# A head's gated recurrence in a one-core Trainium2 backbone step: order of the gates, exponentials, tanhs and roots

## The chip, the core and the metric

The kernel runs on one core of one Trainium2 chip, as one program. A core has a matrix engine (TensorE, PE in the profile; its weight loads are PEld), a vector engine (VectorE, DVE), a scalar engine for activation functions (ScalarE, ACT), GpSimd (POOL) and a queue engine (SyncE, SP). Each takes its own instructions in order, and they wait for each other by semaphores. Matmul results land in PSUM, here eight banks of 512 fp32 numbers per partition; everything else stands in SBUF. The metric is the device time of one execution in microseconds; lower is better. Before: 1744.16 us, the median of 3 runs (1743.37 to 1745.74).

## The reference

One layer for 256 context and 1024 latent tokens of width 1024, in fp32: an adaLN-modulated norm, one input projection, two token mixers in parallel (HGRN2 with 4 heads, and a gated linear recurrence, RG-LRU, of 512 channels in two directions), an output projection, a squared-ReLU MLP and a final norm. The change touches the RG-LRU of a head's 128 channels, for each direction:

```python
r = sigmoid(block_diag(x, wa, ba))
i = sigmoid(block_diag(x, wx, bx))
log_a = -LRU_C * r * softplus(-lam)
a = exp(log_a)
u = sqrt(-expm1(2.0 * log_a)) * (i * x)
h = scan(h[t] = a[t] * h[t-1] + u[t])          # u[0] also gets a[0] * h0
lru_out = (h_f + flip(h_b)) * gelu(lg)
```

Here x is the result of a short convolution over the projected rows lx, and lg is another projected row. The kernel takes -expm1(2 log_a) as (1 + a*a) * tanh(-log_a), which is the same number.

## The kernel before

**Projection.** The input projection has 32 blocks of 128 output channels, 8 for each of 4 heads. A block is three units: 256 context tokens, then twice 512 latent tokens. A unit is 8 times 3 matmuls (`exact_product`, L93: fp32 as a high and a low half each of weights and input, three products), so 24 matmuls into one PSUM bank. Units take banks 0 and 1 in turn. ACT copies a finished unit out of its bank into `mx_stage` (L1749), after the third unit it issues the store to the scratch tensor `proj`. PE may start unit u+2 only when the copy of unit u is done (`staged`). Behind the first unit's copy of a block ACT also makes the high half of the next weights (`in_hi`, L467) and DVE the low half (`in_lo`, L470).

**Turns and steps.** `turns` (L1548) writes the program of every engine. A turn is the 24 units of one head's projection. In each unit u every engine first does its part of the projection (`project`), then one step of the mixer of the head before (`mix`): step u + 4 of head h - 1, and in the last four units steps 0 to 3 of head h. So S_GATES = 15 stands at u = 11. Heads 0 to 2 are mixed beside projection units of the next turn; heads 0 and 1 in a hardware loop, head 2 in a copy of its own. The last head's steps stand beside `out`: the early units of the output projection, 24 units of 18 matmuls, which use banks 0 and 1 as well, but there DVE empties the bank by adding it to x (L2272). A step has one or two of these units; DVE adds them ahead of its mixer part. One of three units also needs the next output weights split (`out_hi` on ACT, `out_lo` on DVE, L2265). After the last of them come the late units, which need the recurrence's result split into `late_hi` and `late_lo` (L2313).

**The recurrence of a head.** Banks 3 to 7 go round through all other matmuls of the mixer (class `Banks`); a matmul waits until the bank's last use has been read. In steps 15 to 18 PE does one gate of one direction, three matmuls over 256, 512 and 512 tokens (L2053), and ACT takes their sigmoids into `r[d]` or `ig[d]` (L1829). ACT's exponential writes the decay `dec` from `r[d]`, tanh overwrites `r[d]`, Square makes `sq` from `dec` (steps 16 and 19). DVE multiplies `ig` by the convolved input xc (L2243) and makes (sq + 1) * r (L2247); ACT takes its root in place (L1847, steps 17 and 20); DVE multiplies `ig` by it (L2181) and scans (L2186, 256 and 1024 tokens). There is one `dec` and one `sq`, so the second direction's exponential waits for the first direction's scans. Step 21 has the Gelu of lg and the last two products on DVE. Where two activations in a row need different tables, an ACT_TABLE_LOAD stands between them; nobody writes it by hand. In `project`, ACT also takes the sigmoids of the forget gates `f` at u = 14 and the SiLUs of gate and queries at u = 18.

**Late weights.** In the last head, step S_LATE_WEIGHTS = 18 splits the weights of the late units (L1875, L2303).

Of the kernel before, what the change touches and what calls it, by code (L numbers as in the profile page):

```python
# [17 lines left out]

# [476 lines left out]
S_GATES = 15  # L495
# [9 lines left out]
S_LATE_WEIGHTS = S_GATES + 3  # L505
# [952 lines left out]
def projections_and_mixers(nc, g, a):  # L1458
# [4 lines left out]
    with ctx:  # L1463
# [27 lines left out]
        dec, sq = buf("dec", row, at_row(11)), buf("sq", row, at_row(12))  # L1491
# [215 lines left out]
        def _(act):  # L1707
# [67 lines left out]
            def mix(h, step):  # L1775
# [48 lines left out]
                if S_GATES <= step < S_GATES + 4:  # L1824
                    d, ax = divmod(step - S_GATES, 2)
                    for n, (t0, tn) in enumerate(TOK_BLOCKS):
# [4 lines left out]
                if step in (S_GATES + 1, S_GATES + 4):  # L1831
                    d = (step - S_GATES) // 4

                    if d:
                        act.wait_ge(scanned, h * 7 + 2)
                    for n in range(3):
                        bk.wait_read(act, h, ("lru", d, 0, n))
                    nc.scalar.activation(dec[:, :], r[d][:, :], ACT.Exp, scale=head_vecs[:, 7 + d:8 + d]
                                         ).then_inc(lru_exp, 1)
                    act.wait_ge(lru_exp, h * 6 + 3 * d + 1)  # L1840
                    nc.scalar.activation(r[d][:, :], r[d][:, :], ACT.Tanh, scale=head_vecs[:, 5 + d:6 + d]
                                         ).then_inc(lru_exp, 1)
                    nc.scalar.activation(sq[:, :], dec[:, :], ACT.Square).then_inc(lru_exp, 1)
                if step in (S_GATES + 2, S_GATES + 5):
                    d = (step - S_GATES - 2) // 3
                    act.wait_ge(gap_ready, h * 2 + d + 1)
                    nc.scalar.activation(sq[:, :], sq[:, :], ACT.Sqrt).then_inc(gap_root, 1)  # L1847
                if step == S_GATES + 6:
                    act.wait_ge(tile_in[T_LG], h * 16 + 16)
                    nc.scalar.activation(lg[:, :], lg[:, :], ACT.Gelu_apprx_tanh).then_inc(lg_ready, 1)  # L1850
# [35 lines left out]
        def _(pe):  # L1886
# [71 lines left out]
            def mix(h, step):  # L1958
# [87 lines left out]
                if S_GATES <= step < S_GATES + 4:  # L2046
                    d, ax = divmod(step - S_GATES, 2)
                    pe.wait_ge(conv, h * CONV_N + CONV_N)
                    pe.wait_ge(lru_w_in, h * 64 + 64)
                    for n, (t0, tn) in enumerate(TOK_BLOCKS):  # L2050
# [29 lines left out]
        def _(dve):  # L2080
# [97 lines left out]
            def scan(h, d):  # L2178
                dve.wait_ge(gap_root, h * 2 + d + 1)
                dve.wait_ge(ix_ready, h * 2 + d + 1)  # L2180
                nc.vector.tensor_tensor(ig[d][:, :], ig[d][:, :], sq[:, :], ALU.mult).then_inc(u_ready, 1)  # L2181
# [306 lines left out]
```

## Time and profile before

| | |
|---|---|
| median of 3 runs | 1744.16 us |
| the profiled execution's own time | 1742.99 us |
| its span, first to last instruction | 1741.2 us |
| mean granted TensorE clock | 0.974 |
| PE, DVE, ACT busy | 95%, 54%, 38% of the span |
| HBM traffic | 119 GB/s over the span |

The profile is of one execution. Busy time is the time in which an engine has an instruction in flight; for PE these overlap, so the start of one matmul to the start of the next is the time it costs. "Idle before" names what ended the pause of an engine ahead of an instruction. The granted clock is TensorE's, as a share of 2.4 GHz: 1.00 or 0.50.

### The profile page before, as it was taken

The numbers are of one execution on the slowest core, as the hardware profiler recorded it, in microseconds if no ns is written. First come the engines' busy times: TensorE is split into PE (matmuls) and PEld (weight loads), VectorE is DVE, ScalarE is ACT, GpSimd is POOL, SyncE is SP. The second block draws the span as 40 slices with busy tenths as digits, with TensorE's granted clock in tenths as the row PEclk, the third lists the DMA queues.
The fourth block names the chain that finished last, engine by engine and source line by source line (L and its number), as shares of the span: only waits on it lengthen the run. The fifth ranks groups of instructions, "written<-read, shape, count | busy, mean of one in ns | idle before, by whom it ended". The sixth has DMA issues, their size and how long they took to land.

```text
span 1741.2 us, 31055 instructions
## 1 busy us (share of the span) xinstructions
PE 1659.5 (95%) x13092; PEld 1399.6 (80%) x13092; DVE 942.0 (54%) x1358; ACT 665.7 (38%) x970; POOL 0.2 (0%) x4
## 2 busy tenths in 40 slices
PE   6999999889989998699999999999999999999997
PEld 5787787778777876587688888888878888888886
DVE  7514533643364446646686665666575444444436
ACT  4432327332733282317474444444442220122103
POOL 0000000000000000000000000000000000000000
PEclk8999999999999999699999999999999999999999
DMA  9553324332433253520052222222372220122102
GB/s 375 210 178 112 117 82 169 111 117 82 169 111 117 82 195 123 225 64 25 25 194 92 89 96 108 91 84 96 124 287 109 109 109 34 75 109 109 55 1 121
DMA packets 63422, 208.20 MB, mean 120 GB/s; under 512 B 8912, under 2 KB 17616, under 8 KB 62928
## 3 DMA queue, kind: packets, MB, share of 16 engines
q1 hardware_dynamic: 58272, 185.35, 29.8%
q10 hardware_dynamic: 5040, 21.22, 3.0%
q8 instruction: 90, 1.47, 0.3%
q14 instruction: 20, 0.16, 0.0%
HBM read 144.40 MB, written 62.13 MB: 119 GB/s over the span
## 4 chain that ended last, share of the span: by engine, by line
PE 49%; DVE 1%; DMA 1%; ACT 0%; issue 0%; SPq 0%; DVEq 0%
PE bank L95 16%; PE bank L96 16%; PE bank L97 16%; DMA hid_raw<-hidden 0%; PE bank L1304 0%; DVE hid_lo L1113 0%; PE bank L746 0%; DMA hidden<-c 0%; DVE x L1375 0%; DVE y_tok L1403 0%; DVE down_lo L1119 0%; DVE c L925 0%; DVE c L927 0%; PE bank L859 0%; SPq L1089 0%
## 5 line engine op out<-in xcount | busy, mean ns | idle before, releaser
L95 PE MATMUL bank<-hid_hi,down_lo 128*128 128x512 f32 (+1 forms) x768 | 273.3, 356 | 3.3 <-DVE x L1375 1.7
L96 PE MATMUL bank<-hid_lo,down_hi 128*128 128x512 f32 (+1 forms) x768 | 272.4, 355 | 0.0
L97 PE MATMUL bank<-hid_hi,down_hi 128*128 128x512 f32 (+1 forms) x768 | 271.6, 354 | 0.0
L1375 DVE SCALAR_TENSOR_TENSOR x<-bank,mod,x 128x512 f32<-128x512 f32 (+1 forms) x216 | 142.1, 660 | 222.4 <-PE bank L97 222.3
L95 PE MATMUL bank<-h_lat_hi,in_lo 128*128 128x512 f32 x512 | 210.0, 410 | 5.0 <-DVE h_lat_lo L401 5.0
L96 PE MATMUL bank<-h_lat_lo,in_hi 128*128 128x512 f32 x512 | 201.9, 394 | 0.0
L97 PE MATMUL bank<-h_lat_hi,in_hi 128*128 128x512 f32 x512 | 201.8, 394 | 0.0
L95 PEld LDWEIGHTS bank<-hid_hi,down_lo 128*128 128x128 f32 x768 | 145.2, 189 | 25.9 <-DVE x L1375 3.0
L97 PEld LDWEIGHTS bank<-hid_hi,down_hi 128*128 128x128 f32 x768 | 145.0, 189 | 20.5
L96 PEld LDWEIGHTS bank<-hid_lo,down_hi 128*128 128x128 f32 x768 | 145.2, 189 | 19.8
L1102 ACT ACTIVATE hid_hi<-hid_raw 128x1280 fp32r<-128x1280 f32 x32 | 40.7, 1274 | 299.7 <-DMA hid_raw<-hidden 299.7
L1749 ACT ACTIVATE mx_stage<-bank,mx_bias 128x512 f32<-128x512 f32 (+1 forms) x96 | 58.6, 615 | 233.9 <-PE bank L97 232.8
L470 DVE TENSOR_TENSOR in_lo<-in_raw,in_hi 128x1024 fp32r<-128x1024 f32 x32 | 39.2, 1225 | 168.9 <-ACT in_hi L467 168.8
L95 PEld LDWEIGHTS bank<-h_lat_hi,in_lo 128*128 128x128 f32 x512 | 97.8, 191 | 26.7 <-DVE h_lat_lo L401 5.2
L97 PEld LDWEIGHTS bank<-h_lat_hi,in_hi 128*128 128x128 f32 x512 | 97.6, 191 | 21.4
L96 PEld LDWEIGHTS bank<-h_lat_lo,in_hi 128*128 128x128 f32 x512 | 98.0, 191 | 19.9 <-issue 1.4
L95 PE MATMUL bank<-h_ctx_hi,in_lo 128*128 128x258 f32 x256 | 80.8, 316 | 7.7 <-issue 6.5
L95 PE MATMUL bank<-h_lat_hi,up_lo 128*128 128x512 f32 x212 | 83.2, 392 | 0.0
L96 PE MATMUL bank<-h_lat_lo,up_hi 128*128 128x512 f32 x212 | 82.6, 390 | 0.0
L97 PE MATMUL bank<-h_lat_hi,up_hi 128*128 128x512 f32 x212 | 82.5, 389 | 0.0
L955 ACT ACTIVATE c<-c,cond_silu 128x512 f32<-128x512 f32 x64 | 46.3, 723 | 83.7 <-DVE c L927 83.3
L97 PE MATMUL bank<-h_ctx_hi,in_hi 128*128 128x258 f32 x256 | 74.3, 290 | 0.0
(258 smaller groups left out, 3271.1 us busy)
## 6 DMA issues: line engine op xcount, KB each, us to landing
proj<-mx_stage ACTq DMA_DIRECT2D x32, 640.0 KB, 6.0
hid_raw<-hidden SPq DMA_DIRECT2D x32, 640.0 KB, 7.4
in_raw<-in_w_in SPq DMA_DIRECT2D x32, 512.0 KB, 6.7
mx_ada_raw<-in_w_ada_rest SPq DMA_DIRECT2D x32, 512.0 KB, 4.8
up_raw<-in_w_ff SPq DMA_DIRECT2D x32, 512.0 KB, 4.3
hidden<-c SPq DMA_DIRECT2D x64, 256.0 KB, 2.0
down_raw<-in_w_ff SPq DMA_DIRECT2D x32, 512.0 KB, 7.3
x<-x_scratch SPq DMA_DIRECT2D x9, 640.0 KB, 6.7
```

Source lines behind the costliest of these rows:

```text
L95: nc.tensor.matmul(out, w_lo, x_hi, start=start, stop=False)
L96: nc.tensor.matmul(out, w_hi, x_lo, start=False, stop=False)
L97: return nc.tensor.matmul(out, w_hi, x_hi, start=False, stop=stop)
L470: nc.vector.tensor_tensor(ring.lo[:, s, :], ring.raw[:, s, :], ring.hi[:, s, :].bitcast(F32), ALU.subtract).then_inc(ring.lo_ready[s], 1)
L955: self.nc.scalar.activation(self.c[n][:, :], self.c[n][:, :], ACT.Relu, bias=self.bias[:, 2 * q + s, 1:2]).then_inc(self.relu[n], 1)
L1102: self.nc.scalar.activation(self.hid[slot][2][:, :], self.hid[slot][0][:, :], ACT.Copy).then_inc(self.hid_hi_ready, 1)
L1375: nc.vector.scalar_tensor_tensor(xs, self.unit_bank(u)[:, 0:tn], g.m(40 + m, int(b > 0)), xs, ALU.mult, ALU.add).then_inc(self.unit_added[ ...
L1749: nc.scalar.activation(stage[:, s, t0:t0 + n], bank[:, 0:n], ACT.Identity, bias=bias[:, s, c:c + 1]).then_inc(staged[s], 1)
```

## The change

All four gates of a head are done in two steps: PE does both gates of direction 0 in step 15 and both of direction 1 in step 16, and ACT their sigmoids. Both directions' exponentials, tanhs and squares stand in step 17, both roots in step 18, the Gelu in step 19. The root is taken in `r[d]` instead of `sq`, so that `sq` can be used again: the second Square waits for DVE's first product (`gap_ready`). The second direction has a decay of its own, `dec[1]`, in the row of lx, and the exponential's wait for the first scans goes. DVE's products follow: `ig` times xc in steps 16 and 17, both (sq + 1) * r in step 17, the scans in steps 18 and 19, the last products in step 20. The split of the late weights moves to step 21.

```diff
-S_LATE_WEIGHTS = S_GATES + 3
+S_LATE_WEIGHTS = S_GATES + 6
...
-        dec, sq = buf("dec", row, at_row(11)), buf("sq", row, at_row(12))
+        dec, sq = [buf("dec0", row, at_row(11)), buf("dec1", row, at_row(13))], buf("sq", row, at_row(12))
...
-                if S_GATES <= step < S_GATES + 4:
-                    d, ax = divmod(step - S_GATES, 2)
-                    for n, (t0, tn) in enumerate(TOK_BLOCKS):
+                if step in (S_GATES, S_GATES + 1):
+                    d = step - S_GATES
+                    for ax, n in product(range(2), range(3)):
+                        t0, tn = TOK_BLOCKS[n]
                         name = ("lru", d, ax, n)
                         bk.wait_full(act, h, name)
...
-                if step in (S_GATES + 1, S_GATES + 4):
-                    d = (step - S_GATES) // 4
-
-                    if d:
-                        act.wait_ge(scanned, h * 7 + 2)
-                    for n in range(3):
-                        bk.wait_read(act, h, ("lru", d, 0, n))
-                    nc.scalar.activation(dec[:, :], r[d][:, :], ACT.Exp, scale=head_vecs[:, 7 + d:8 + d]
-                                         ).then_inc(lru_exp, 1)
-                    act.wait_ge(lru_exp, h * 6 + 3 * d + 1)
-                    nc.scalar.activation(r[d][:, :], r[d][:, :], ACT.Tanh, scale=head_vecs[:, 5 + d:6 + d]
-                                         ).then_inc(lru_exp, 1)
-                    nc.scalar.activation(sq[:, :], dec[:, :], ACT.Square).then_inc(lru_exp, 1)
-                if step in (S_GATES + 2, S_GATES + 5):
-                    d = (step - S_GATES - 2) // 3
-                    act.wait_ge(gap_ready, h * 2 + d + 1)
-                    nc.scalar.activation(sq[:, :], sq[:, :], ACT.Sqrt).then_inc(gap_root, 1)
-                if step == S_GATES + 6:
+                if step == S_GATES + 2:
+                    for d in range(DIRS):
+
+                        for n in range(3):
+                            bk.wait_read(act, h, ("lru", d, 0, n))
+                        nc.scalar.activation(dec[d][:, :], r[d][:, :], ACT.Exp, scale=head_vecs[:, 7 + d:8 + d]
+                                             ).then_inc(lru_exp, 1)
+                        act.wait_ge(lru_exp, h * 6 + 3 * d + 1)
+                        nc.scalar.activation(r[d][:, :], r[d][:, :], ACT.Tanh, scale=head_vecs[:, 5 + d:6 + d]
+                                             ).then_inc(lru_exp, 1)
+                        if d:
+                            act.wait_ge(gap_ready, h * 2 + 1)
+                        nc.scalar.activation(sq[:, :], dec[d][:, :], ACT.Square).then_inc(lru_exp, 1)
+                if step == S_GATES + 3:
+                    for d in range(DIRS):
+                        act.wait_ge(gap_ready, h * 2 + d + 1)
+                        nc.scalar.activation(r[d][:, :], r[d][:, :], ACT.Sqrt).then_inc(gap_root, 1)
+                if step == S_GATES + 4:
                     act.wait_ge(tile_in[T_LG], h * 16 + 16)
...
-                if S_GATES <= step < S_GATES + 4:
-                    d, ax = divmod(step - S_GATES, 2)
+                if step in (S_GATES, S_GATES + 1):
+                    d = step - S_GATES
                     pe.wait_ge(conv, h * CONV_N + CONV_N)
                     pe.wait_ge(lru_w_in, h * 64 + 64)
-                    for n, (t0, tn) in enumerate(TOK_BLOCKS):
+                    for ax, n in product(range(2), range(3)):
+                        t0, tn = TOK_BLOCKS[n]
                         name = ("lru", d, ax, n)
...
-                nc.vector.tensor_tensor(ig[d][:, :], ig[d][:, :], sq[:, :], ALU.mult).then_inc(u_ready, 1)
+                nc.vector.tensor_tensor(ig[d][:, :], ig[d][:, :], r[d][:, :], ALU.mult).then_inc(u_ready, 1)
...
-                    nc.vector.tensor_tensor_scan(view(r[d]), view(dec), view(ig[d]),
+                    nc.vector.tensor_tensor_scan(view(r[d]), view(dec[d]), view(ig[d]),
...
-                if step in (S_GATES + 1, S_GATES + 3):
-                    d = (step - S_GATES) // 2
+                if step in (S_GATES + 1, S_GATES + 2):
+                    d = step - S_GATES - 1
                     for n in range(3):
                         bk.wait_read(dve, h, ("lru", d, 1, n))
                     nc.vector.tensor_tensor(ig[d][:, :], ig[d][:, :], xc[:, :], ALU.mult).then_inc(ix_ready, 1)
-                if step in (S_GATES + 1, S_GATES + 4):
-                    d = (step - S_GATES) // 4
-                    dve.wait_ge(lru_exp, h * 6 + 3 * d + 3)
-                    nc.vector.scalar_tensor_tensor(sq[:, :], sq[:, :], 1.0, r[d][:, :], ALU.add, ALU.mult
-                                                   ).then_inc(gap_ready, 1)
                 if step == S_GATES + 2:
+                    for d in range(DIRS):
+                        dve.wait_ge(lru_exp, h * 6 + 3 * d + 3)
+                        nc.vector.scalar_tensor_tensor(r[d][:, :], sq[:, :], 1.0, r[d][:, :], ALU.add, ALU.mult
+                                                       ).then_inc(gap_ready, 1)
+                if step == S_GATES + 3:
                     scan(h, 0)
-                if step == S_GATES + 5:
+                if step == S_GATES + 4:
                     scan(h, 1)
...
-                if step == S_GATES + 6:
+                if step == S_GATES + 5:
                     dve.wait_ge(scanned, h * 7 + 6)
```

How the instructions move is seen best on ACT, in the copy for head 2, from the copy of unit u13 (the first `mx_stage` row) to that of u15 (the last). `mx_r_510` and `mx_r_511` are `r[0]` and `r[1]`, `mx_ig_512` and `mx_ig_513` are `ig[0]` and `ig[1]`, `mx_f` the forget gates. Before:

```order
L1749 ACTIVATE mx_stage<-bank,mx_bias 128x512
L1829 ACT_TABLE_LOAD
L1829 ACTIVATE mx_r_511<-bank,mx_head_vecs 128x256
L1829 ACTIVATE mx_r_511<-bank,mx_head_vecs 128x512 x2
L1847 ACT_TABLE_LOAD
L1847 ACTIVATE mx_sq<-mx_sq 128x1280
L1749 ACTIVATE mx_stage<-bank,mx_bias 128x512
L1753 DMA proj<-mx_stage 128x1280
L1767 ACT_TABLE_LOAD
L1767 ACTIVATE mx_f_493<-mx_f_493 128x1280
L1767 ACTIVATE mx_f_494<-mx_f_494 128x1280
L1829 ACTIVATE mx_ig_513<-bank,mx_head_vecs 128x256
```

The same engine and place after, from the copy of u13 to that of u14:

```order
L1750 ACTIVATE mx_stage<-bank,mx_bias 128x512
L1838 ACT_TABLE_LOAD
L1838 ACTIVATE mx_dec_514<-mx_r_510,mx_head_vecs 128x1280
L1841 ACTIVATE mx_r_510<-mx_r_510,mx_head_vecs 128x1280
L1845 ACTIVATE mx_sq<-mx_dec_514 128x1280
L1838 ACTIVATE mx_dec_515<-mx_r_511,mx_head_vecs 128x1280
L1841 ACTIVATE mx_r_511<-mx_r_511,mx_head_vecs 128x1280
L1845 ACTIVATE mx_sq<-mx_dec_515 128x1280
L1750 ACTIVATE mx_stage<-bank,mx_bias 128x512
```

And after, from the store behind u14 to the copy of u15:

```order
L1754 DMA proj<-mx_stage 128x1280
L1768 ACT_TABLE_LOAD
L1768 ACTIVATE mx_f_493<-mx_f_493 128x1280
L1768 ACTIVATE mx_f_494<-mx_f_494 128x1280
L1849 ACT_TABLE_LOAD
L1849 ACTIVATE mx_r_510<-mx_r_510 128x1280
L1849 ACTIVATE mx_r_511<-mx_r_511 128x1280
L1747 ACTIVATE mx_bias<-bank 128x2
L1750 ACTIVATE mx_stage<-bank,mx_bias 128x256
```

The sigmoids of the gates went ahead of the copy of u13; the six activations of both directions stand between the copies of u13 and u14, and both roots with a table load between those of u14 and u15.

On DVE, in the last head, `x<-bank` are the adds that empty the early units' banks. Before, from the first product with xc to the first scan's product:

```order
L2243 TENSOR_TENSOR mx_ig_512<-mx_ig_512,mx_xc 128x1280
L2247 SCALAR_TENSOR_TENSOR mx_sq<-mx_sq,mx_r_510 128x1280
L2272 SCALAR_TENSOR_TENSOR x<-bank,mod,x 128x512 x2
L2181 TENSOR_TENSOR mx_ig_512<-mx_ig_512,mx_sq 128x1280
L2186 SCALAR_TENSOR_TENSOR mx_r_510<-mx_dec,mx_ig_512 128x256
```

After, the same place:

```order
L2246 TENSOR_TENSOR mx_ig_512<-mx_ig_512,mx_xc 128x1280
L2275 SCALAR_TENSOR_TENSOR x<-bank,mod,x 128x512 x2
L2246 TENSOR_TENSOR mx_ig_513<-mx_ig_513,mx_xc 128x1280
L2250 SCALAR_TENSOR_TENSOR mx_r_510<-mx_sq,mx_r_510 128x1280
L2250 SCALAR_TENSOR_TENSOR mx_r_511<-mx_sq,mx_r_511 128x1280
L2268 TENSOR_TENSOR mx_out_lo<-mx_out_raw,mx_out_hi 128x1024
L2275 SCALAR_TENSOR_TENSOR x<-bank,mod,x 128x256
L2184 TENSOR_TENSOR mx_ig_512<-mx_ig_512,mx_r_510 128x1280
```

Both products that wait for ACT's squares now stand behind the adds of u13 and u14 and ahead of the split of the next output weights and the add of u15.

## Rows read from the trace of the kernel before

**Rows 1.** The page's first section: busy us (share of span) xinstructions.
```profile
PE 1659.5 (95%) x13092; PEld 1399.6 (80%) x13092; DVE 942.0 (54%) x1358; ACT 665.7 (38%) x970; POOL 0.2 (0%) x4
```

**Rows 2.** Table by stretches: length, busy PE, PEld, DVE, ACT, POOL; clock, DMA share, GB/s.
```profile
260.00:320.00 60.00, 60.00 (x459) 46.69 (x458) 27.43 (x24) 44.53 (x51) 0.00 (x0) 1.00 0.48 164
```

**Rows 3.** Timeline of PE: start, duration, instruction; turn 1, u11 to u18.
```profile
265.86 2.42 PE L2053 MATMUL bank<-mx_xc,mx_lru_w 128*128 128x256 f32 x6
267.71 0.68 PE L95 MATMUL bank<-h_ctx_hi,in_lo 128*128 128x258 f32 x1
...
270.99 2.31 PE L2053 MATMUL bank<-mx_xc,mx_lru_w 128*128 128x256 f32 x6
272.74 0.79 PE L95 MATMUL bank<-h_lat_hi,in_lo 128*128 128x512 f32 x1
...
278.62 2.31 PE L2053 MATMUL bank<-mx_xc,mx_lru_w 128*128 128x256 f32 x6
...
288.72 0.68 PE L95 MATMUL bank<-h_ctx_hi,in_lo 128*128 128x258 f32 x1
...
302.97 0.61 PE L106 MATMUL bank<-mx_ada_raw,cond_silu 128*2 128x256 f32 x8
303.51 0.39 PE L95 MATMUL bank<-h_ctx_hi,in_lo 128*128 128x258 f32 x1
```

**Rows 4.** Timeline of ACT in the same turn.
```profile
268.02 1.64 ACT L1829 ACTIVATE mx_r<-bank,mx_head_vecs 128x256 f32<-128x256 f32 x3
...
275.65 1.37 ACT L1838 ACTIVATE mx_dec<-mx_r,mx_head_vecs 128x1280 f32<-128x1280 f32 x1
...
278.32 1.25 ACT L1843 ACTIVATE mx_sq<-mx_dec 128x1280 f32<-128x1280 f32 x1
279.48 0.67 ACT L1749 ACTIVATE mx_stage<-bank,mx_bias 128x512 f32<-128x512 f32 x1
...
284.40 1.27 ACT L1847 ACTIVATE mx_sq<-mx_sq 128x1280 f32<-128x1280 f32 x1
286.43 0.69 ACT L1749 ACTIVATE mx_stage<-bank,mx_bias 128x512 f32<-128x512 f32 x1 [0.76 <-PE bank L97]
...
287.72 1.28 ACT L1767 ACT_TABLE_LOAD   x1 [0.60 <-ACT mx_stage L1749]
289.01 2.44 ACT L1767 ACTIVATE mx_f<-mx_f 128x1280 f32<-128x1280 f32 x2
...
292.85 0.18 ACT L1746 ACTIVATE mx_bias<-bank 128x2 f32<-128x2 f32 x1
293.06 0.48 ACT L1749 ACTIVATE mx_stage<-bank,mx_bias 128x256 f32<-128x256 f32 x1
```

**Rows 5.** Waits of PE, whole span: us in total, times, longest.
```profile
PE bank L1937 <- issue: 22.1, 7, 4.5
...
PE bank L95 <- PEq L1463: 3.9, 1, 3.9
...
PE bank L95 <- DVE x L2272: 1.0, 1, 1.0
```

**Rows 6.** Table by stretches, behind the pause at the block change near 838 us.
```profile
838.10:841.50 3.40, 3.03 (x10) 2.77 (x11) 0.48 (x1) 0.00 (x0) 0.00 (x0) 0.50 0.55 186
```

**Rows 7.** Timeline of DVE, last head.
```profile
805.41 2.33 DVE L2186 TENSOR_TENSOR_SCAN mx_r<-mx_dec,vecs_sb,mx_ig 128x1024 f32<-128x1024 f32 x1
807.65 1.20 DVE L2265 TENSOR_TENSOR mx_out_lo<-mx_out_raw,mx_out_hi 128x1024 fp32r<-128x1024 f32 x1
808.77 0.48 DVE L2272 SCALAR_TENSOR_TENSOR x<-bank,mod,x 128x256 f32<-128x256 f32 x1
...
814.38 1.48 DVE L2247 SCALAR_TENSOR_TENSOR mx_sq<-mx_sq,mx_r 128x1280 f32<-128x1280 f32 x1
...
834.61 0.75 DVE L2272 SCALAR_TENSOR_TENSOR x<-bank,mod,x 128x512 f32<-128x512 f32 x1 [3.33 <-PE bank L97]
835.27 1.48 DVE L2313 TENSOR_TENSOR mx_late_lo<-mx_lg,mx_late_hi 128x1280 fp32r<-128x1280 f32 x1
```

More of the change, by code:

```diff
@@ L17 @@
 from contextlib import ExitStack
+from itertools import product
 F32 = mybir.dt.float32
```

## The prediction

> **What bounds the kernel now.** The page's first section comes first: PE (TensorE's matmuls) is busy 95% of the span, ACT (ScalarE) 38% and DVE (VectorE) 54% [rows 1]. An average says nothing of a stage, so the table by stretches is next: from 260 to 320 us, the stretch of one turn in which a head's recurrence runs, PE is busy 60.00 of 60.00 us at granted clock 1.00 [rows 2]. What the recurrence does on ACT and DVE is hidden there behind the projection units on PE, and nothing can be gained from PE while its matmuls stay the same. So the only question is whether PE keeps its cover. Between a unit and the next but one on PE stands an ACT instruction: units alternate between two PSUM banks (PSUM holds the matmuls' results), and PE may begin unit u+2 only when ACT has copied unit u out of its bank (the stage copy, L1749). ACT takes its instructions in order, so every run of ACT work put between two stage copies must be shorter than the PE work that covers it. The timelines of PE and ACT in that stretch give both lengths.
>
> **PE's terms.** Unit numbers are u of the turn; step S_GATES is u11. [rows 3] A group of three gate matmuls takes 267.71 - 265.86 = 1.85 us after the modulation rows, 272.74 - 270.99 = 1.75 after a unit. A 256-token unit after gates takes 270.99 - 267.71 = 3.28, a 512-token unit after gates 278.62 - 272.74 = 5.88. Units u15 to u17, one of 256 and two of 512, take 302.97 - 288.72 = 14.25; less 3.28 and halved, a 512 unit with no gates ahead takes 5.48, so gates cost 0.40 at the first matmul behind them, and a 256 unit without them takes 2.88. Modulation: 303.51 - 302.97 = 0.54.
>
> **PE after the change.** Six gates follow u11 and six follow u12, instead of three after each of u11 to u14. From 265.86: 1.85 + 1.75 gates, 3.28 for u12, 2 x 1.75 gates, 5.88 for u13, 5.48 for u14, 0.54: u15 starts at 288.14, 0.58 earlier than at 288.72, because two restarts at 0.40 go. The gates' banks: five rotate, so the sixth gate matmul waits for ACT's first sigmoid. That ends at about 268.5 (the group of three starts at 268.02 and takes 1.64) [rows 4]; PE comes to its sixth after about 3.0 of its 3.6 us, at 268.8. I cost this at nothing; the cover is 0.3 us, and if it is gone, some tenths per head are lost.
>
> **ACT after the change.** u13 leaves PE at 282.12, and the stage copy of u13 follows (0.67 us). Behind it now stand, without a stage copy between them, one table load (287.72 to 289.01, 1.29), exp and tanh (275.65 to 278.32, 2.67), square (278.32 to 279.48, 1.16), and exp, tanh, square once more, 3.83 [rows 4]. The second square also waits for VectorE's first product, 1.48 us [rows 7], which fits beside the second exp and tanh: this wait costs nothing. u14's stage copy so starts at 282.12 + 0.67 + 1.29 + 3.83 + 3.83 = 291.74 and ends at 292.41. u16 needs that bank, and PE is ready for u16 at 288.14 + 2.88 = 291.02. **First stall: 1.39 us.** u16 runs from 292.41 to 297.89.
>
> Behind u14's stage copy stand the store and the table load (286.43 to 287.72, 1.29), 1.29 for the load, the two sigmoids of the forget gates (2.44), then the new place of both roots: a table load (1.29) and two roots, of 1.27 each alone, taken as 2.44 like the sigmoid pair; then bias (292.85 to 293.06, 0.21) and the stage copy of u15, 0.48. That is 291.74 + 1.29 + 1.29 + 2.44 + 1.29 + 2.44 + 0.21 + 0.48 = 301.18. u17 needs u15's bank; PE is ready at 297.89. **Second stall: 3.29 us.** Then 5.48 + 0.54: u18 starts at 307.20 instead of 303.51, **3.69 us later per head**. After that the run ahead of u16's copy is one load and the Gelu, under 3 us against 6 of PE, and nothing waits. The weights that u18 needs are split in time: high half on ACT by 302.4, low half on VectorE behind the first scan, by about 305.5. Three heads go this way: 11.1 us.
>
> **Edits at nothing.** The second decay's row is that of lx, the convolution's input, last read before u11; the next head's load of lx already waits for the stored tile, which comes after both scans. The second exponential's wait for the first scan goes, and nothing comes of it, since VectorE's order is not what ACT runs against here. SP's queue keeps its order. Matmuls, activations and VectorE operations keep their number and shapes, so only waits and table loads differ.
>
> **The clock.** The trace has one long pause of PE in a stream of full-width matmuls: 3.9 us idle at 838 us [rows 5], and the granted clock stood at 0.50 (1.2 GHz) from 838.1 to 841.5 [rows 6]. No row shows a pause of the second stall's size, 3.29; it is nearer to 3.9 than to none, so I take one fall per head: 3.4 us at half speed, 1.7 lost, 5.1 in three heads. Ends: 0 (the clock stays) and two falls per head, 10.2. The first stall I take to cost no clock.
>
> **The last head** runs beside the early output units, where VectorE empties PE's two banks. A unit has 18 matmuls instead of 24: 4.11 us for 512 tokens, 2.16 for 256. VectorE's adds for u13 and u14 now stand ahead of ix1 and both gap products, and out_lo and u15's add behind them. Counted from the end of u14: add 0.75, ix1 1.48, gap 1.48, ACT's square 1.25, second gap 1.48, out_lo 1.20, add 0.48 [rows 4, 7]: 8.1 us, against 2.16 + 4.11 = 6.3 until PE wants u17: 1.8 stalled. u18 waits for u16's add behind scan 0 (root ready at about 8.6, product 1.5, scans 2.9, add 0.75: 13.75, against 8.1 + 4.11 = 12.2): 1.5. u20 waits for u18's add behind scan 1 and out_lo: about 0.9. Together 4.3; the 1.0 wait for the adds of before [rows 5] goes, and two restarts of 0.40: **+2.5**. Bounds: 0 to 5, since I placed adds and roots. The late weights' split moves three steps later on both engines; it is not needed before the last early unit and costs nothing. The tail gains nothing from an earlier recurrence: late_lo starts at 835.27, directly behind the add of the last early unit (834.61, 0.75) [rows 7], which stays ahead of it.
>
> **Table loads.** Three fewer per head in the first three heads and four in the last: 13 x 1.29 = 16.8 us of ACT time [rows 4], all beside a full PE, so off the path: zero. What it would make of the time if it were on the path is bounded by the third rival. The Trainium skill (ScalarE: Activation LUTs, "Table sets: the hidden batching unit") advises to batch calls by table set, all exps and then all roots, and by it this change is good; with its price of about 2.66 us for a switch the ACT time freed would be 35 us by estimate.
>
> **Sum.** 11.1 + 5.1 + 2.5 = 18.7 us on 1742.99, the profiled execution's own time (span 1741.2), gives 1761.7. The median of the runs shown, 1744.16, lies 1.2 above that execution, so I forecast **1762**.
>
> **Rivals.**
> 1. *Stalls without the clock.* PE stalls as worked out, but the clock stays at full speed: 13.6 us, 1757. For it: 3.29 is under 3.9. Against: only 0.6 under.
> 2. *More stalls.* The first stall and those of the last head lower the clock too, or gates wait for banks: about 4 more falls at 1.7 and 0.5 per head, 8 us, 1770. The price of a fall is bounded by one row only.
> 3. *Faster: ACT's shorter list carries over to PE.* (The Trainium skill's rule on table sets, named above, would have it so.) Two restarts fewer in four heads, 3.2 us, and the wait of 1.0 goes: 1744.2 - 4.2 = 1740. It decides for this if ACT's run between the copies of u13 and u14 stays below about 8.2 us and the next below about 6; by rows they are 9.6 and 9.0 from start to start.
> 4. *Absorbed.* The delay is taken back in PE's waits at the head's scores (L1937, 22.1 us over 7 waits) [rows 5]: 2.5 is left, 1746.7, or nothing if the last head's term is 0. Against: those waits end by "issue", no other engine, so they begin later with PE.
>
> **Chances.** Forecast 0.47, first rival 0.22, second 0.18, absorbed 0.09, faster 0.04. About 0.2% (3.5 us) is what a measurement of this kernel tells from no change. Slower holds the first three (0.87) and a little of absorbed (0.02): 0.89; the same gets 0.07, faster 0.04. The range leaves out faster, absorbed and the upper half of the second rival: 1750 to 1771.
>
> **What would show it.** In the profile after: u16 and u17 of three turns have a gap in front of them, ended by the stage copy (L1750), some 1.4 and 3.3 us; PE is busy about 55 of 60 us where it was 60.00; the granted clock falls once in these stretches; ACT's table loads are 13 fewer and its busy time some 17 us less. I am wrong if PE's waits name no stage copy there, if the two runs on ACT are shorter than 9.6 and 9.0 us, or if u18 starts less than 2 us late.

## The result and the profile after

The kernel after takes 1763.45 us (median of 4 runs, 1762.1 to 1764.53), the kernel before beside it 1743.78 us (4 runs); the ratio is 1.0108, 95% interval 1.0096 to 1.0121. That is slower by 19.7 us, and 1762 was forecast, with 1750 to 1771 as range. The profiled execution took 1764.53 us with a span of 1762.7. Executions in the slow state are left out of every time and ratio below: this is one of the twelve of experiment 2, 2759 us at a mean granted clock of 0.555.

The first rows are those that answer to [rows 1] and [rows 2]: the page's busy times (us, share, instructions), the stretch from 260 to 320 us (columns as in [rows 2]), and PE's waits in the whole span.

```profile
PE 1665.7 (94%) x13092; PEld 1401.8 (80%) x13092; DVE 941.4 (53%) x1358; ACT 648.7 (37%) x957; POOL 0.2 (0%) x4
```

```profile
260.00:320.00 60.00, 55.74 (x279) 42.92 (x278) 27.87 (x25) 38.28 (x47) 0.00 (x0) 0.97 0.42 146
```

```profile
PE bank L1939 <- issue: 23.3, 8, 4.6
PE bank L96 <- ACT mx_stage L1750: 13.6, 7, 2.9
...
PE bank L96 <- PEq L1464: 3.9, 1, 3.9
PE bank L96 <- DVE x L2275: 3.3, 3, 1.7
```

ACT is busy 17.0 us less and has 13 instructions fewer: the saved table loads, all real. The end came later all the same. PE, full from 260 to 320 before, now has 4.26 us without a matmul there. Its wait on the stage copy (L1750), one of 1.0 us in the whole span before, is now 13.6 us in seven waits; 4.3 of them lie in this stretch, and the longest, 2.9, is in front of u17. The wait at the scores (L1939, 23.3) is about what it was [rows 5]: nothing was taken back there.

Now the timeline of PE after, the two places in the same turn where PE stood idle (the bracket: idle time before, and what ended it):

```profile
295.10 0.50 PE L96 MATMUL bank<-h_lat_hi,in_lo 128*128 128x512 f32 x1 [1.37 <-ACT mx_stage L1750]
...
303.74 0.80 PE L96 MATMUL bank<-h_lat_hi,in_lo 128*128 128x512 f32 x1 [2.89 <-ACT mx_stage L1750]
```

And ACT beside it, from the copy of u13 (284.74) to that of u15 (303.21), which answers to [rows 4]:

```profile
284.74 0.69 ACT L1750 ACTIVATE mx_stage<-bank,mx_bias 128x512 f32<-128x512 f32 x1 [4.79 <-PE bank L98]
285.44 1.28 ACT L1838 ACT_TABLE_LOAD   x1
286.74 1.37 ACT L1838 ACTIVATE mx_dec<-mx_r,mx_head_vecs 128x1280 f32<-128x1280 f32 x1
...
293.22 1.25 ACT L1845 ACTIVATE mx_sq<-mx_dec 128x1280 f32<-128x1280 f32 x1
294.38 0.67 ACT L1750 ACTIVATE mx_stage<-bank,mx_bias 128x512 f32<-128x512 f32 x1
...
296.94 2.44 ACT L1768 ACTIVATE mx_f<-mx_f 128x1280 f32<-128x1280 f32 x2
299.40 1.28 ACT L1849 ACT_TABLE_LOAD   x1
300.69 2.43 ACT L1849 ACTIVATE mx_r<-mx_r 128x1280 f32<-128x1280 f32 x2
303.03 0.15 ACT L1747 ACTIVATE mx_bias<-bank 128x2 f32<-128x2 f32 x1
303.21 0.47 ACT L1750 ACTIVATE mx_stage<-bank,mx_bias 128x256 f32<-128x256 f32 x1
```

ACT has no pause here but one of 0.60 us, between the copy of u14 and the next table load; it is late. Copy to copy it takes 9.64 us (u13 to u14) and 8.83 (u14 to u15), where the forecast had 9.6 and 9.0. Each idle time of PE ends about half a microsecond to 0.7 after a copy starts.

Last, the three turns from their first gate matmul to their first score matmul, by stretches (length first, clock third from the end): before, then after.

```profile
265.86:317.93 52.07, 52.07 (x269) 40.43 (x266) 25.03 (x21) 43.73 (x51) 0.00 (x0) 1.00 0.54 187
440.81:492.88 52.07, 52.07 (x268) 40.43 (x265) 25.04 (x21) 43.74 (x51) 0.00 (x0) 1.00 0.54 187
610.02:662.09 52.07, 52.07 (x269) 40.43 (x266) 24.96 (x21) 43.84 (x51) 0.00 (x0) 1.00 0.56 190
```

```profile
267.46:325.74 58.28, 54.02 (x269) 41.48 (x266) 24.81 (x21) 39.81 (x48) 0.00 (x0) 0.97 0.48 167
448.78:508.46 59.68, 55.42 (x269) 42.46 (x266) 24.90 (x21) 39.80 (x48) 0.00 (x0) 0.94 0.46 163
625.26:683.58 58.32, 54.26 (x269) 41.57 (x266) 24.75 (x21) 39.88 (x48) 0.00 (x0) 0.97 0.49 169
```

This view makes the account. The turns grew by 6.21, 7.61 and 6.25 us, 20.1 together. The last head, from its first gates to the late stage, grew by 2.7, from 55.5 to 58.2. The rest of the span gives -1.2 in these two executions (1.6 more ahead of the first gates, 2.6 less between the turns, 0.2 less at the end), and 20.1 + 2.7 - 1.2 = 21.6 is the difference of the spans. In the turns the granted clock is not 1.00 any more; the low stretches themselves, one at the end of each second stall:

```profile
303.30:306.70 3.40, 2.96 (x7) 2.41 (x8) 3.37 (x4) 3.37 (x4) 0.00 (x0) 0.50 0.01 2
484.20:491.00 6.80, 5.94 (x14) 4.69 (x15) 6.76 (x7) 4.84 (x7) 0.00 (x0) 0.50 0.01 3
661.70:665.10 3.40, 3.40 (x10) 2.63 (x9) 3.40 (x4) 3.37 (x4) 0.00 (x0) 0.50 0.00 0
```

### The profile page after: what moved, and what is told of

Read it like the earlier page. It is cut to its first block, busy times and chain, and to the rows that moved or that the text cites. A ratio compares the mean times of both kernels' runs of the same rounds, so it can differ in the third digit from the quotient of the medians.

```text
span 1762.7 us, 31028 instructions
## 1 busy us (share of the span) xinstructions
PE 1665.7 (94%) x13092; PEld 1401.8 (80%) x13092; DVE 941.4 (53%) x1358; ACT 648.7 (37%) x957; POOL 0.2 (0%) x4
## 4 chain that ended last, share of the span: by engine, by line
PE 48%; DVE 1%; DMA 1%; ACT 0%; issue 0%; SPq 0%; DVEq 0%
PE bank L96 16%; PE bank L97 16%; PE bank L98 16%; DMA hid_raw<-hidden 0%; PE bank L1305 0%; DVE hid_lo L1114 0%; PE bank L747 0%; DVE x L1376 0%; DVE y_tok L1404 0%; DMA hidden<-c 0%; SPq L1090 0%; DVE down_lo L1120 0%; DVE c L926 0%; DVE c L928 0%; PE bank L860 0%
## 5 line engine op out<-in xcount | busy, mean ns | idle before, releaser
L1750 ACT ACTIVATE mx_stage<-bank,mx_bias 128x512 f32<-128x512 f32 (+1 forms) x96 | 58.6, 615 | 258.9 <-PE bank L98 257.9
L97 PE MATMUL bank<-h_ctx_lo,in_hi 128*128 128x258 f32 x256 | 74.1, 289 | 0.0
```

The source lines that it names most:

```text
L97: nc.tensor.matmul(out, w_hi, x_lo, start=False, stop=False)
L1750: nc.scalar.activation(stage[:, s, t0:t0 + n], bank[:, 0:n], ACT.Identity, bias=bias[:, s, c:c + 1]).then_inc(staged[s], 1)
```

## The experiments

Each experiment has the label of its run behind its name, and "run 2" is experiment 2. A chain is the exponential, tanh and square of one direction.

The theory (A): PE waits for stage copies that stand late in ACT's order, behind a longer run of activations, and the granted clock falls behind the longer of the two waits. The rivals: six gate products in a row cost PE itself (B); the loss sits elsewhere, in the last head or in VectorE's scans (C); the clock's falls cost nothing at the end. Ratios are to the kernel before on the same chip, with 95% intervals.

**1. The gates alone** (e1_gates_only). The kernel before with its loops over gates regrouped, on PE and ACT:

```
-if S_GATES <= step < S_GATES + 4:
-    d, ax = divmod(step - S_GATES, 2)
-    for n, (t0, tn) in enumerate(TOK_BLOCKS):
+if step in (S_GATES, S_GATES + 1):
+    d = step - S_GATES
+    for ax, n in product(range(2), range(3)):
```

> The kernel before with the gates alone regrouped: six gate products of a direction in one step and six in the next, sigmoids with them, while exponentials, roots, GELU, scans and stage copies keep their steps. Theory A (what costs is the run of ScalarE activations that stands between two stage copies): no such run is longer than before, so no stall of 1 us or more before the units of steps 17 and 18, and the time is that of before within 3 us, 1741 to 1747. Rival B (six gate products in a row cost TensorE: banks, or their changes of weights): the loss of the change or a good part of it is already here, 1752 or more; of B a weaker form is the change of weights alone, 0.9 us a head or 3.5 in all by the products' own 4.0 us a step after against about 3.6, 1747.

Measured: 1742.7 us, ratio 0.9996 (0.9986 to 1.0006). Its first turn, by stretches:

```profile
269.10:321.15 52.05, 52.05 (x269) 40.44 (x266) 24.89 (x21) 42.38 (x50) 0.00 (x0) 1.00 0.55 187
```

52.05 against 52.07, full and at full clock. B falls in both forms: bunched gates cost nothing, and they save nothing either.

**2. The copies between the chains** (e2_copies_between). The changed order in three heads, with two copies moved up on ACT. Gelu and the first scan are a step later, and the last head is as before; the roots stay in step 18, where the kernel after has them. From the edit on ACT:

```
+            def project(h, u, last):
+                if first(h) or u not in (14, 15):
+                    unit_copy(h, u, last)
...
+                    if at["exp"][d] == now:
+                        if d:
+                            between_chains(h, step)
...
+                        if d:
+                            behind_chains(h, step)
...
+            def between_chains(h, step):
+                if not is_last(h):
+                    unit_copy(h + 1, 14, False)
+
+            def behind_chains(h, step):
+                if not is_last(h):
+                    unit_copy(h + 1, 15, False)
```

> The changed order of gates, exponentials and roots in the first three heads, but the stage copy of unit 14 of the next head stands between the two exponential chains and that of unit 15 right behind them, so in front of the second direction's sigmoids; roots one step later (step 18), GELU in step 20, both scans in step 19; the last head in the order of before with its late weights where they were. ScalarE runs as many activations and as few table loads in these three heads as after. Theory A (copies late behind a run of activations): both stalls (1.4 and 3.1 us a head) go and with them the clock's falls, 1740 to 1746. Rival B (gates bunched on TensorE): the stalls' sum may go but 3 to 4 us stay, 1747 to 1750. Rival C (the loss sits in the VectorE or in the scans or elsewhere, not in the copies): 1755 or more.

Measured: 1744.83 us, ratio 1.0007 (0.9996 to 1.0018). ACT from the copy of u13 to that of u15, and the first turn by stretches:

```profile
282.20 0.69 ACT L1760 ACTIVATE mx_stage<-bank,mx_bias 128x512 f32<-128x512 f32 x1 [4.79 <-PE bank L108]
...
288.03 0.67 ACT L1760 ACTIVATE mx_stage<-bank,mx_bias 128x512 f32<-128x512 f32 x1
...
293.40 0.47 ACT L1760 ACTIVATE mx_stage<-bank,mx_bias 128x256 f32<-128x256 f32 x1
```

```profile
264.92:317.65 52.73, 52.31 (x268) 40.47 (x265) 25.00 (x21) 39.82 (x48) 0.00 (x0) 1.00 0.53 185
```

The run from copy to copy is 5.83 and 5.37 us, and the loss is gone, though the same three heads' activations are batched and the same nine table loads saved (ACT has 961 instructions, 970 before). C falls for the turns. The first turn is 0.66 longer than before, 0.42 of it a wait of PE for u16's copy, now behind the roots. Nine loads saved bought nothing measurable: ACT's time has no price here, its place has.

**3 and 4. The roots a step later**, in all heads (e3_roots_later), and in the first three alone with the last head as before (e7_roots_later_heads):

```
-                if step == S_GATES + 3:
+                if step == S_GATES + 4:
                     for d in range(DIRS):
                         act.wait_ge(gap_ready, h * 2 + d + 1)
...
-                if step == S_GATES + 4:
+                if step == S_GATES + 5:
                     act.wait_ge(tile_in[T_LG], h * 16 + 16)
...
-                if step == S_GATES + 3:
-                    scan(h, 0)
                 if step == S_GATES + 4:
+                    scan(h, 0)
                     scan(h, 1)
```

> The kernel after with both roots one step later (step 19), GELU and the second direction's scan in steps 20 and 19, in all heads. The second direction's sigmoids still stand before the copy of unit 15. Theory A: the roots' 4.9 us and their table load no longer stand between the copies of units 15 and 16, and the copy of 15 waits for the f sigmoids' alone: the second stall of 3.1 us goes and the falls of the clock with it (1.7, 3.4, 1.7 us lost), the first stall of 1.4 stays, about 1 us may come at a unit behind: 1747 to 1753. Rival (the first stall sets the rest too: what is taken from the second is lost at the next unit): 1758 or more.

Measured: 1759.29 us, ratio 1.0093 (1.0072 to 1.0115): outside what theory A was given, and inside what its rival was given. The trace tells the two apart. Each turn costs 1.63 more than before, as the theory has it with only the first stall left. But from the last head's gates to its late stage it takes 8.2 more than before, 5.6 more than after. Both scans of the last head now stand on VectorE ahead of adds that empty PE's banks; PE waits 5.1 us at one place (825.5 to 830.6), and the granted clock is at 0.50 from 828.7 to 835.5 us. PE's waits over the whole span show both: 6.8 us for VectorE's adds (L2274), and what is left of the stage copies.

```profile
PE bank L96 <- DVE x L2274: 6.8, 2, 5.1
...
PE bank L96 <- ACT mx_stage L1750: 5.1, 4, 1.4
```

The expectation had looked at the turns only. So the run was made again without that:

> The roots and the first scan one step later again (as in e3_roots_later), but in the first three heads alone; the last head is in the order of before. In e3 each turn cost 1.63 over before with one stall of 1.4 left and no fall of the clock, and the last head 8.2. Theory A (e3 missed because in the last head the late roots have no matmuls of a next head over them): 1743 + 3 x 1.6 = 1748, 1746 to 1751. Rival (the 16 us of e3 are in the turns too): 1755 or more.

Measured: 1747.76 us, ratio 1.0022 (1.0011 to 1.0032). Its first turn, by stretches:

```profile
263.09:316.79 53.70, 52.34 (x268) 40.51 (x265) 24.82 (x21) 39.70 (x48) 0.00 (x0) 1.00 0.51 182
```

1.63 a turn at clock 1.00: taking 3.7 us (a table load and two roots) from in front of u15's copy removes the second stall and the clock's fall; the first stall alone brings no fall.

**5. The last head in the order of before** (e4_last_head_old). The kernel after, with a table of steps that the loops on PE, ACT and VectorE read:

```
+def at_steps(h):
+    if is_last(h):
+        return dict(gate=lambda d, ax: 2 * d + ax, exp=(1, 4), root=(2, 5), gelu=6, ix=(1, 3), gap=(1, 4), scan=(2, 5), end=6)
+    return NEW
...
-S_LATE_WEIGHTS = S_GATES + 6
+S_LATE_WEIGHTS = S_GATES + 3
```

> The kernel after, with the last head alone in the order of before (gates a gate a step, its late weights loaded where they were). Theory A: the last head gave +2.7 us from its gates to the late stage's start by the two traces, so 1760.8, a ratio of 1.0098 to before in place of 1.0108. Rival (the last head's gates and late weights cost nothing or the gain is taken back in the late stage): 1763.5.

Measured: 1761.87 us, ratio 1.0098 (1.0082 to 1.0115). By the trace the last head's 2.7 us went to 0.0. By the times the difference to the kernel after has the expected size, but the two intervals overlap: it is the trace that shows this term.

**6. The first copy early, the second late** (e8_first_copy_early). As run 5, but u14's copy between the chains; u15's stays behind f sigmoids and roots.

```
+            def project(h, u, last):
+                if first(h) or u != 14:
+                    unit_copy(h, u, last)
...
+            def between_chains(h, step):
+                if not is_last(h):
+                    unit_copy(h + 1, 14, False)
+
+            def behind_chains(h, step):
+                pass
```

> The kernel with the changed order in three heads and the last head as before (e4_last_head_old, 1761.9), but the stage copy of unit 14 stands between the two exponential chains; that of unit 15 stays behind the second direction's sigmoids and both roots. Theory A1 (the copy of unit 15 sets unit 17 by itself, whatever unit 16 did): the first stall goes, and unit 17, reached 1.4 us earlier, waits 1.4 longer, 4.5 in place of 3.1; each turn takes what it took, 1760 to 1764 with the clock's falls no fewer. Theory A2 (two stalls that add up, as the forecast's sum had them): 1.4 a head less, 1757.7.

Measured: 1761.67 us, ratio 1.0112 (1.0092 to 1.0131). The idle time in front of u17, first turn:

```profile
300.56 0.69 PE L106 MATMUL bank<-h_lat_hi,in_lo 128*128 128x512 f32 x1 [4.76 <-ACT mx_stage L1760]
```

There is one wait of 4.76 in place of 1.37 and 2.89. The turns take 58.69, 58.42 and 58.51 us, as long as the first and third of run 5 (58.50 and 58.31; its second, 59.79, has a fall of the clock twice as long). A1 is right, and A2's 1757.7 lies below the interval: the two stalls are not two costs. The last late copy, u15's, sets u17, and what PE gained ahead of it is waited away.

**7. Two more table loads between the chains** (e6_two_loads_more), by a root of one element a partition, unused:

```
+if not d and not is_last(h):
+    nc.scalar.activation(tiny[:, :], g.eps[:, 0:1], ACT.Sqrt)
```

> The kernel after with one root of a single element a partition between the two chains of exponential, tanh and square, in the first three heads: two more table loads and one small activation, some 2.8 us more on ScalarE between the copies of units 13 and 14 in each turn, its result unused. Theory A (the run of activations between the copies lands on TensorE one to one): unit 16 waits 1.4 + 2.8 = 4.2 us, unit 17 3.1 still, 8.4 more in all and perhaps a fall or two of the clock (1.7 each): 1771 to 1777. Rival (ScalarE, busy 37% of the span, takes it up before the copies): 1763.5.

Measured: 1772.39 us, ratio 1.0169 (1.0152 to 1.0186): inside theory A's interval, far from the rival. The detail was different. In the first turn u16 waits 4.3 us, and no wait is listed for u17. PE's waits from 260 to 320 us, the stretch around u16's start, and u17 in the second turn:

```profile
PE bank L96 <- ACT mx_stage L1751: 4.3, 1, 4.3
```

```profile
295.90:302.70 6.80, 5.95 (x14) 4.69 (x15) 1.49 (x1) 6.16 (x7) 0.00 (x0) 0.50 0.47 173
```

```profile
489.39 0.50 PE L96 MATMUL bank<-h_lat_hi,in_lo 128*128 128x512 f32 x1 [1.54 <-ACT mx_stage L1751]
```

The clock fell already in the wait for u16 (which starts at 296.75), and u16 ran at 0.50 until 302.7, 2.1 us ahead of u15's copy (304.86). In the second turn the low stretch is 3.4 us instead of 6.8, and u17 waits 1.54 us. The turns are 59.85, 59.80 and 59.62 us all the same: half speed in front of a copy that is late anyway costs next to nothing here; it takes the place of the wait.

**8 to 11. Matmuls in the stalls.** 12 matmuls into a free bank in front of u17 (e5_filler, experiment 8, and again as e11_filler_again), 6 more in front of u16 (e9_both_filled), and the kernel after again beside the last two (e10_after_again). Results are unused.

```
+if step == S_GATES + 5 and not is_last(h):
+    filler(h)
...
+def filler(h):
+    name = ("lru", 1, 1, 2)
+    bk.wait_read(pe, h, name)
+    for kt in range(4):
+        exact_product(nc, g.bank[bk.bank(name)][:, 0:512], ring.hi[:, 1, kt * P:(kt + 1) * P],
+                      ring.lo[:, 1, kt * P:(kt + 1) * P], norm.moving(g.h_hi, kt, 2),
+                      norm.moving(g.h_lo, kt, 2), kt == 0, kt == 3)
```

> The kernel after with 12 extra matmuls of one bank (2.7 us of TensorE, result unused, a bank that is free there) in front of unit 17 in the first three turns: they stand in the second stall (2.85 to 3.05 us) and end before the copy of unit 15 frees the bank. Theory of the clock (an idle TensorE in the second stall is what lets the granted clock fall for 3.4, 6.8 and 3.4 us behind it, 1.7 + 3.4 + 1.7 lost): unit 17 starts when it did, the falls at 303, 484 and 661 us go: 1756.6. Rival 1 (the falls have another cause, or cost nothing): 1763.5. Rival 2 (TensorE is not waiting there and work adds up): 1771, 2.7 more a turn. If the first stall alone can bring a fall, one or two falls stay: 1758 to 1762.

Measured: 1761.05 us, ratio 1.0097 (1.0075 to 1.0118). By the trace the falls at 303, 484 and 661 us are gone, the three turns are at clock 1.00, and unit 17 waits no more. But only 2.4 of the 6.8 us came off by the median, so the time is not the theory's 1756.6. Four runs are too few for what the clock does elsewhere, so more were made:

> The kernel after once more, to be timed on the chip on which the two with filling matmuls are: 1762 to 1765, a ratio of 1.0108 to before.

> e5_filler once more (12 matmuls in the second stall of three turns), in more rounds and beside the kernel after. By e5's trace the three turns took 14.3 in place of 20.1 over before, 5.8 less, and some of it was given back between turns (+0.8, +1.7 by the steps). Theory of the clock: 3 to 6 less than the kernel after, 1758 to 1760. Rival (what the fall costs in the turn comes back whole elsewhere, so the clock's term isn't in the end time): no more than 1.5 less.

> The kernel after with 6 extra matmuls in the first stall (1.35 us in 1.4) and 12 in the second, results unused, in three turns: TensorE has no pause in the turns, and unit 17 still starts behind the copy of unit 15. Theory of the clock: no fall in the turns, so what e11 has or up to 1.5 less. Rival (the filled first stall is work that unit 16 waits for): 1 us a turn more than e11.

Measured side by side: after again 1767.68 us, 1.0135 (1.0114 to 1.0155), higher than expected; one stall filled 1760.24, 1.0107 (1.0089 to 1.0125); both filled 1759.37, 1.0099 (1.0081 to 1.0117). The fillings take 4.9 and 6.3 us off by the ratios (0.0028 and 0.0036 of 1743). The intervals of one filling and of after overlap a little, those of both fillings and after by 0.0003. First turns by stretches, one filled, then both:

```profile
267.33:324.23 56.90, 55.36 (x280) 42.67 (x277) 24.81 (x21) 39.80 (x48) 0.00 (x0) 1.00 0.50 171
```

```profile
265.92:322.86 56.94, 56.76 (x286) 43.66 (x283) 24.80 (x21) 39.80 (x48) 0.00 (x0) 1.00 0.48 171
```

In the turns the clock's part is shown: in all nine turns of the three filled runs the clock stays at 1.00 with the second stall filled, and the turns are 1.3 to 2.8 us shorter than after's, though PE does 12 or 18 matmuls more. So PE's pause is what let the clock fall there. At the end of the kernel it is less clear. Against the first measurement of after (1.0108) the two fillings take off 0.2 and 1.6 us in place of 4.9 and 6.3. All nine executions of after have a mean of 1764.5 us, the sixteen with a filling one of 1760.0: 4.6 less, give or take 2.3, though from different chips and times. Added work did make the kernel faster, but how much of the turns' gain reaches the end is known only roughly.

With both filled, PE has hardly a pause (56.76 of 56.94, clock 1.00) and the turn is still 4.87 us longer than before: a PE that is full, here in part with unused work, is no proof that PE sets the end. So ACT's order costs 4.83, 4.84 and 4.65 us in the three turns with the second stall filled, 14.3 in all, and the rest of the 20.1, 5.7, is the clock. In the second profile of after (e10_after_again) the turns grew by 6.11, 6.45 and 6.25, so the clock's part there is 4.5. Over the whole span the stretches at 0.50 (without the last, at its end) add to 95.6 us after and to 85.3 before; half of the difference is 5.1.

None of these versions is faster than before beyond its interval; the nearest are run 1 (0.9996) and run 2 (1.0007).

## Why the prediction was right

The sign, the place and the mechanism came out. One term was wrong, another was somewhat small, and that the sum came so near is in part luck.

- *First and second stall.* Forecast 1.39 and 3.29 us; measured 1.37 and 2.89 idle (2.70 in the third turn). By starts of matmuls u16 comes 295.10 - 290.61 = 4.49 us after u15 and u17 303.74 - 295.10 = 8.64 after u16, where the forecast's own lengths are 2.88 and 5.48: 1.61 + 3.16 = 4.77 against 1.39 + 3.29 = 4.68. Shown by runs 2 to 4 and 7: copies moved up or work taken from in front of them remove the loss, more work there adds to it. One thing in the reasoning was loose: it added the stalls as if each had a price of its own. Run 6 shows that only u15's copy counts for the turn's end; the sum was right since the second stall had been worked out behind the first. The second run on ACT, 8.83, is a little shorter than the 9.0 that the forecast had named as a sign of being wrong; the stall came all the same.
- *Two restarts saved: wrong.* u15 starts 290.61 - 267.46 = 23.15 us after the first gates, against 22.86 before [rows 3]: 0.29 later, where 0.58 earlier was forecast. The 0.40 is no cost of a restart. Six gates in a row take 4.0 us to the next unit's first matmul (267.46 to 271.46) in place of 3.60, and the weight loads show what the 0.40 is:

```profile
269.29 0.19 PEld L2056 LDWEIGHTS bank<-mx_xc,mx_lru_w 128*128 128x128 f32 x1 [0.24 <-issue]
269.72 0.62 PEld L2056 LDWEIGHTS bank<-mx_xc,mx_lru_w 128*128 128x128 f32 x3 [0.24 <-issue]
...
271.44 0.19 PEld L96 LDWEIGHTS bank<-h_ctx_hi,in_lo 128*128 128x128 f32 x1 [0.24 <-issue]
271.87 0.19 PEld L97 LDWEIGHTS bank<-h_ctx_lo,in_hi 128*128 128x128 f32 x1 [0.24 <-issue]
271.99 0.19 PEld L98 LDWEIGHTS bank<-h_ctx_hi,in_hi 128*128 128x128 f32 x1
```

  A gate matmul of 512 columns is two records 0.43 us apart. From the first gate to the second (269.29 to 269.72) the step is 0.43 as inside a gate, and so it is at the unit (271.44 to 271.87), whose own steps are 0.12. The 0.4 behind the gates is thus the last gate matmul still running when the unit's first one is recorded; it belongs to the gates, and regrouping can't save it. Run 1 shows the sum over a turn: 52.05 against 52.07. The gates' banks cost nothing, as forecast.
- *The clock, 1.7 a head.* Measured as the turns' 6.21, 7.61 and 6.25 less the 4.83, 4.84 and 4.65 of the filled ones: 1.4, 2.8, 1.6. One head had a fall of 6.8 us, two of 3.4. The choice to put 3.29 nearer to 3.9 than to none was right; and as forecast the first stall costs no clock (run 4). The trace of before had a shorter pause that speaks for it, among matmuls of 32 columns: 2.67 us, with the clock at 0.50 behind it.

```profile
186.12 0.33 PE L1937 MATMUL bank<-mx_q,mx_k 128*32 128x32 f32 x7 [2.67 <-issue]
```

```profile
186.10:189.50 3.40, 3.38 (x14) 2.70 (x14) 3.15 (x8) 0.00 (x0) 0.00 (x0) 0.50 0.02 5
```

- *The last head, +2.5.* Measured +2.7. Three stalls where forecast, ended by VectorE's adds:

```profile
829.12 0.50 PE L96 MATMUL bank<-mx_early_hi,mx_out_lo 128*128 128x512 f32 x1 [1.75 <-DVE x L2275]
834.83 0.36 PE L96 MATMUL bank<-mx_early_hi,mx_out_lo 128*128 128x256 f32 x1 [1.33 <-DVE x L2275]
841.54 0.50 PE L96 MATMUL bank<-mx_early_hi,mx_out_lo 128*128 128x512 f32 x1 [0.23 <-DVE x L2275]
```

  1.75, 1.33 and 0.23 where 1.8, 1.5 and 0.9 were worked out: 3.3 in place of 4.3. The forecast also took off 0.8 for two restarts; if none was saved here, as in the turns, that makes up for most of the difference.
- *Edits at nothing.* Nothing else shows: PE's waits name no other new releaser in the turns.
- *The sum.* Per turn 3.69 + 1.7 = 5.4 was forecast; 6.7 was measured here and 6.3 in e10_after_again. Of the 1.3 too little, about 1.0 is the gates' saving that did not come (0.58 at u15's start and 0.40 in u15 itself), the rest the stalls and the clock. Turns and last head together grew by 22.7 and 21.4 us in the two profiles, where 18.7 was forecast. The median, 19.7 us above before, lies nearer to the forecast, and that is luck: the rest of the span gave 1.2 back in the first profile and took 3.4 more in the second. From the third turn's scores to the last head's gates the clock stood low for 27.3 us after and for 34.1 before; the stretches of after, then of before:

```profile
716.30:743.60 27.30, 9.95 (x326) 9.32 (x325) 22.86 (x31) 12.50 (x18) 0.00 (x0) 0.50 0.92 363
```

```profile
694.70:725.40 30.70, 13.12 (x341) 12.49 (x342) 23.73 (x32) 14.36 (x22) 0.00 (x0) 0.50 0.83 326
769.80:773.20 3.40, 3.40 (x19) 3.40 (x17) 1.84 (x3) 1.64 (x2) 0.00 (x0) 0.50 0.20 33
```

  That part is no property of the kernel as far as the runs show: in after's second profile (e10_after_again) it was 34.1 again.

The rivals: *stalls without the clock* is nearly what the filled runs show, 1759 to 1761 where 1757 was put, and the kernel itself does not do it. *More stalls* did not come: the clock stayed at 1.00 around the stalls of the last head and behind the first stalls, though in one of three turns the fall was twice as long as the forecast's. *Absorbed* fell: the scores' wait did not shrink, 23.3 against 22.1. *Faster by shorter ACT* fell by the copies' distances, 9.64 and 8.83 us, and by run 2: with ACT's order mended and nine loads fewer the time is that of before. So the advice of the Trainium skill (ScalarE: Activation LUTs, "Table sets: the hidden batching unit"), to batch calls by table set, holds for ACT's own time, 17.0 us less for 13 loads, and did not carry to the end of this kernel.

## What to carry to other kernels

Before grouping activations by function, find what else the same in-order engine has to do for the bottleneck engine (here: emptying PSUM banks), and measure the distance between two of these duties against the work that covers it; group inside that distance, or put the duty between the groups. Of several late duties in a row, whose times that engine alone sets, add only the last one's lateness, not each. Leave the last repetition of a loop out of a reordering until its own cover is counted: it has no next head over it.

## What was not expected of the hardware

- The granted clock fell behind pauses of PE of 2.70 to 2.90 us (three of three in each of two profiles of the kernel after), not behind 1.37 us, and for 3.4 or 6.8 us at 0.50. Putting 12 matmuls into the pause kept it at 1.00 in the turn, which got shorter by it (58.28 to 56.90 us in the first). The clock also falls elsewhere, and not in every execution at the same places.
- A fall of the clock in front of a unit that waits for a late copy costs next to nothing (run 7: the wait in front of u17 went from 2.89 to none in the first turn and to 1.54 in the second, where the fall was half as long, and both turns took 59.8 us).
- The start of a matmul's record is not always where its cost begins: behind float32 gate matmuls, with steps of 0.43 us, the next unit's first record starts at 271.46 while the last gate's runs to 272.0, and the unit's second follows only at 271.98. Lengths read from such starts put 0.4 us of the gates on the unit.
